# Output projection and feed-forward opening: order of the loads on the transfer queue, and place of one copy

**Trace summary.** The page is one execution under the profiler, slowest core; times in us unless marked ns, Lnnn a source line. Parts: engine busy times, 40 slices in busy tenths (PEclk is TensorE's granted clock), DMA queues, the critical chain, the costliest instruction groups (busy, mean ns, idle before and its releaser), DMA issues. The chain is left out here.

```text
span 2807.5 us, 39696 instructions
## 1 busy us (share of the span) xinstructions
PE 2511.9 (89%) x13948; PEld 2279.7 (81%) x13948; DVE 1904.6 (68%) x3630; ACT 1313.0 (47%) x2480; POOL 320.3 (11%) x346
## 2 busy tenths in 40 slices
PE   5999999995669996999795969879999999999998
PEld 4899989995557775888784758679999998888887
DVE  6689879984768886766553434377888775566464
ACT  4465434442558884465343303255555554333342
POOL 0120000004720002111101323200000000000000
PEclk7999999997879997898798989999999999999999
DMA  3353523436710003232324575545547556546474
GB/s 116 124 178 118 176 96 111 137 117 169 207 48 12 12 12 118 78 108 79 108 84 171 194 220 177 205 156 173 173 143 236 162 158 202 165 158 217 153 243 144
DMA packets 337120, 396.85 MB, mean 141 GB/s; under 512 B 28800, under 2 KB 274432, under 8 KB 331968
## 3 DMA queue, kind: packets, MB, share of 16 engines
q1 hardware_dynamic: 303408, 371.72, 41.3%
q10 hardware_dynamic: 33552, 23.04, 2.5%
HBM read 269.38 MB, written 124.55 MB: 140 GB/s over the span
## 5 line engine op out<-in xcount | busy, mean ns | idle before, releaser
L389 PE MATMUL proj_ps<-x_hi,win_hi 128*128 128x384 f32 x1064 | 363.9, 342 | 35.4 <-DVE win_lo L573 22.0
L389 PE MATMUL proj_ps<-x_lo,win_hi 128*128 128x384 f32 x1064 | 361.1, 339 | 0.0
L389 PE MATMUL proj_ps<-x_hi,win_lo 128*128 128x384 f32 x1064 | 361.0, 339 | 0.0
L2481 PE MATMUL ff_ps<-ffx_hi,w_hi 128*128 128x384 f32 x896 | 303.4, 339 | 22.8 <-DVE ffx_lo L2557 9.3
L2481 PE MATMUL ff_ps<-ffx_hi,w_lo 128*128 128x384 f32 x896 | 302.1, 337 | 0.0
L2481 PE MATMUL ff_ps<-ffx_lo,w_hi 128*128 128x384 f32 x896 | 301.8, 337 | 0.0
L2877 PE MATMUL ff_ps<-w_hi,hid_lo 128*128 128x512 f32 x672 | 261.4, 389 | 0.0
L2877 PE MATMUL ff_ps<-w_lo,hid_hi 128*128 128x512 f32 x672 | 261.4, 389 | 0.0
L2877 PE MATMUL ff_ps<-w_hi,hid_hi 128*128 128x512 f32 x672 | 261.4, 389 | 0.0
L389 PEld LDWEIGHTS proj_ps<-x_hi,win_hi 128*128 128x128 f32 x1064 | 204.0, 192 | 40.0 <-DVE x_lo L577 22.8
L2958 DVE TENSOR_TENSOR hid_lo<-hid_raw,hid_hi 128x1024 fp32r<-128x1024 f32 x84 | 102.8, 1224 | 180.0 <-ACT hid_hi L2887 180.0
(11 more groups left out here) (305 smaller groups left out, 5565.4 us busy)
## 6 DMA issues: line engine op xcount, KB each, us to landing
s_hq_s<-ff_stage SPq DMA_DIRECT2D x32, 1344.0 KB, 6.2
hid_raw<-s_hq_s SPq DMA_DIRECT2D x84, 512.0 KB, 4.3
win_raw<-in_w_in SPq DMA_DIRECT2D x38, 1024.0 KB, 5.4
w_raw<-in_w_ff_in SPq DMA_DIRECT2D x32, 1024.0 KB, 5.5
pack_in<-s_dn_s SPq DMA_DIRECT2D x24, 1024.0 KB, 7.0
w_raw<-in_w_ff_out SPq DMA_DIRECT2D x16, 1024.0 KB, 7.1
w_part<-in_w_ff_out SPq DMA_DIRECT2D x16, 1024.0 KB, 7.0
s_gate_s<-proj_stage SPq DMA_DIRECT2D x32, 384.0 KB, 6.0
```

Of the source, the lines that this page charges most:

```text
L389: mm = pe.matmul(out, w[:, q, k], x[:, q, k], start=k == 0 and first == 0, stop=k == KH - 1 and first == 2)
L2481: mm = pe.matmul(out, w[:, q, k], x[:, q, k], start=fresh and k == 0 and first == 0, stop=k == KH - 1 and first == 2, skip_group_check=not ...
```

**Old kernel.**

| what | before |
|---|---|
| median of 3 runs | 2807.98 us |
| profiled execution | 2809.34 us, span 2807.5 us |
| TensorE busy (matmul) | 2511.9 us, 89% |
| VectorE, ScalarE, GpSimd busy | 1904.6, 1313.0, 320.3 us |
| stage start, 1670.0 to 1683.5 us | TensorE 0.00 us busy, transfers at 317 GB/s |
| 1742.6 to 1754.6 us (a steady tile) | TensorE 12.00 of 12.00 us busy, granted clock 1.00 |
| 1754.6 to 1803.2 us | TensorE 35.17 of 48.60 us busy, granted clock 0.89 |
| 1840.4 to 1875.0 us (opening of the feed-forward) | TensorE 20.56 of 34.60 us busy, granted clock 0.90 |
| 1875.0 to 2053.0 us | TensorE 178.00 of 178.00 us busy |
| load of 512 KB into `merged_in`, issue to landing | 4.2 us least, 5.5 median, 13.7 longest |
| load of 1 MB of `w_ff_in`, issue to landing | 5.5 us median |

**Task.**

```python
merged = sigmoid(g_a) * (attn_out @ w_attn_branch) + sigmoid(g_b) * (dn_out @ w_dn_branch)
x = x + rms_norm(merged @ w_out, ln1_post_g)
hid = jnp.square(jax.nn.relu(rms_norm(x, ln2_pre_g) @ w_ff_in))
x = x + rms_norm(hid @ w_ff_out, ln2_post_g)
```

**Change tried.** A merged tile is asked for one step earlier in the queue, ahead of the residual of the tile before it; the residual of tile 0 goes behind the loads of `w_out`. The opening's loads, which were issued in one go behind the residual of tile 8, are issued in four parts: a block of weights behind the residual of tile 7, two quarters of the tokens each behind the residuals of tiles 8 and 9, and a block of weights behind that of tile 10. On ScalarE, the opening's split number 5 comes ahead of the copy and store of the last turned tile.

```diff
--- before.py
+++ after.py
@@ -2115,28 +2115,32 @@
         sp.dma_start(gains[1][:], io["ln2_pre_g"][0].partition_broadcast(P)).then_inc(s["const_in"], 16)
         sp.dma_start(ident[:], io["ident"]).then_inc(s["const_in"], 16)
 
-        def load(u, t):
-            row, tok = bass.ds(t, 1), bass.ds(t * P, P)
-
+        def load_merged(u, t):
             sp.wait_ge(s["m_lo"], t + 1)
-            sp.dma_start(mt[:, u].rearrange("p k t -> p (k t)"), io["m_s"][row].rearrange("a p k t -> p (a k t)")).then_inc(m_in[u], 16)
-
+            sp.dma_start(mt[:, u].rearrange("p k t -> p (k t)"), io["m_s"][bass.ds(t, 1)].rearrange("a p k t -> p (a k t)")).then_inc(m_in[u], 16)
+
+        def load_residual(u, t):
             sp.wait_ge(s["h_done"], t + 1)
-            sp.dma_start(xt[u][:], io["x"][tok, :]).then_inc(x_in[u], 16)
-        load(0, 0)
+            sp.dma_start(xt[u][:], io["x"][bass.ds(t * P, P), :]).then_inc(x_in[u], 16)
+        load_merged(0, 0)
         for k in range(KD):
             sp.dma_start(raw[:, k], io["w_out"][k * P:(k + 1) * P, :]).then_inc(raw_in[k], 16)
-        load(1, 1)
-        with sp.Fori(1, NT // 2 - 2) as i:
+        load_merged(1, 1)
+        load_residual(0, 0)
+        with sp.Fori(0, NT // 4) as i:
             for u in range(2):
-                load(u, i * 2 + u)
-        for t in range(NT - 4, NT):
-            load(t % 2, t)
-            if t == NT - 4:
+                load_merged(u, i * 2 + (u + 2))
+                load_residual(1 - u, i * 2 + (u + 1))
+        for t in range(NT // 2 + 1, NT):
+            if t + 1 < NT:
+                load_merged((t + 1) % 2, t + 1)
+            load_residual(t % 2, t)
+            if t == NT - 5:
                 sp.wait_ge(s["w_lo"], KD)
                 for u in range(2):
                     sp.wait_ge(stored[u], 32 * (NT // 4 + 1))
-                seam["opening_loads"](sp)
+            if t >= NT - 5 and t < NT - 1:
+                seam["opening_load"](sp, t - (NT - 5))
 
     def gpsimd(pool):
         pool.sem_inc(s["m_lo"], 2)
@@ -2269,9 +2273,9 @@
         seam["token_weight_hi"](act, 2)
         act.wait_ge(s["post_normed"], NT + 2)
         seam["token_weight_hi"](act, 3)
-        store(act, 1, LAST)
         act.wait_ge(s["pre_sq"], NT)
         seam["token_weight_hi"](act, 5)
+        store(act, 1, LAST)
 
     def vector(dve):
         dve.sem_inc(s["h_done"], 2)
@@ -2419,11 +2423,15 @@
     def load_w(sp, u, f):
         sp.dma_start(raw[:, u].rearrange("p k f n -> p k (f n)"), io["w_ff_in"].rearrange("(k p) n -> p k n", p=P)[:, :, bass.ds(f * 256, 256)]).then_inc(w_in[u], 16)
 
-    def opening_loads(sp):
-        load_w(sp, 0, 0)
-        for quad in (X11, X12, X21, X22):
-            load_x(sp, 0, quad)
-        load_w(sp, 1, 1)
+    def opening_load(sp, n):
+
+        if n == 0:
+            load_w(sp, 0, 0)
+        elif n < 3:
+            for quad in ((X11, X12), (X21, X22))[n - 1]:
+                load_x(sp, 0, quad)
+        else:
+            load_w(sp, 1, 1)
 
     def sync(sp):
         def store(u, j, f, half):
@@ -2682,7 +2690,7 @@
                     follow["opening_lo"](dve, q)
         steps(dve, step)
         hidden_sums(1, 2 * NJ - 1)
-    seam |= {"opening_loads": opening_loads, "token_weight_hi": token_weight_hi, "token_weight_lo": token_weight_lo, "early_sums": early_sums}
+    seam |= {"opening_load": opening_load, "token_weight_hi": token_weight_hi, "token_weight_lo": token_weight_lo, "early_sums": early_sums}
     return {"sync": sync, "tensor": tensor, "scalar": scalar, "vector": vector, "acc": acc, "s": s, "stored": stored, "count": count}
```

**Forecast.** TensorE, busy for the whole 12.00 us of a steady tile, was taken as the bound, so only its holes could be won: 12 + 1.8 + 4.5 + 1.3, some 19 us, or 2789 us, between 2783 and 2799.

**Outcome.** New time over old: 0.9948, so faster.

| what | before | after |
|---|---|---|
| median of 11 runs of each | 2810.26 us | 2794.82 us |
| lowest to highest | 2785.16 to 2819.73 us | 2784.66 to 2801.45 us |
| profiled execution, its span | 2809.34 us, 2807.5 us | 2789.06 us, 2787.2 us |
| first load of the stage issued at | 1670.93 us | 1661.16 us |
| from there to TensorE's resuming with the feed-forward's second block ("the stage") | 204.02 us | 193.60 us |

The ratio of after to before is 0.9948, 95% interval 0.9925 to 0.997: faster by 0.5%, some 15 us, with an interval of 8 to 21 us. The two profiled spans differ by 20.3 us, but the table takes that apart: 9.77 us of it lie ahead of the stage, where the change touches no instruction; the part behind is the same to 0.1 us. The stage itself is 10.42 us shorter (204.02 - 193.60).

A forecast was written before the change was run, and what follows sets the result against it.

The forecast's parts named there:

- Hole: Before the turn of tile 7: 10.5 to 13 of TensorE's 13.4 us wait go, called 12 us.
- Clock: Turn and products behind the 13.4 us wait, slow at a lower clock, return to steady-tile times: 1.8 us more.
- Stage's start: At the stage's start the residual no longer stands before the weights: 0.5 MB at 317 GB/s, held to about 1.3 us.
- The end: Split 5 ahead is ready about when product 3 ends: 4 to 5 us with the next block's sums, counted as 4.5.

**Why the prediction was right, and where its sum was not.**

The forecast was 2789 us, 19 us less than before (its four terms add up to 19.6), with a range of 2783 to 2799; the median came to 2794.8, the ratio of 0.9948 stands for about 15 us, and the stage that the change touches became 10.4 us shorter in the traces. The direction, the place and the main mechanism were right; the size was too large.

**Main cause, shown.** In the kernel before, TensorE stood idle for 13.4 us before the turn of tile 7 (the turn is its transposition of a finished tile), since the merged tile 9 was issued behind 5 MB of the feed-forward's opening loads and took 12.15 us to land. After the change it stands behind 1 MB, lands in 6.9 us, and the wait is 2.1 us. With the opening's loads spread and nothing else changed, the wait was 2.05 us and the stage 7.65 us shorter; with the rest of the change kept and the loads in one go, it was gone, with 4.05 us before the next turn in its place. So either the spread or the earlier asking takes most of the hole away.

**Hole: forecast 12 us back, measured 8.3.** That tile 9 would land in 5 to 8 us and leave a wait of 0 to 3 us was right (6.9 and 2.1). By its own rows it should have put 10.2 to 13.2 us, not 10.5 to 13, which leaves its 12 as it is. What failed was the step that only the merged tiles had to be followed: "Tile 10, behind the token quarters, has until about 1797 and should make it". It did make it, but the stores did not. ScalarE's store of tile 6 landed after 11.45 us, where the stage's stores had taken 4.0 to 6.3 us before the change. It ran beside the token quarters (the feed-forward's loads of turned tokens) on SyncE's queue, with the transfer engines busy all the time, and VectorE could not write tile 8 into that buffer before. That put 2.0 and 1.0 us before the turns of tiles 8 and 9: 5.1 us of waits are left of 13.4. When 1.5 MB of the quarters were issued one tile later, the delay moved from one store to the next, and the waits went from 2.0 and 1.0 us to 0 and 3.1. In the kernel before, that collision could not show: the store of tile 6 was issued at 1801.11 us, at the end of the hole, when the loads were done, and landed in 4.0 us.

The Trainium skill, DMA: Bandwidth & Descriptors, section "Issuing engines are not separate DMA queues", says that transfers started by different engines run on the same 16 transfer engines and interleave. The trace agrees: a store on ScalarE's own queue went from 4.00 to 11.45 us beside loads of SyncE's.

**Clock: forecast 1.8 us back, measured none.** The slow turn and products behind the old hole were counted as gone with it. But the products behind the remaining wait of 2.1 us ran at a granted clock of 0.87 and took 13.6 us instead of 11.8; between the turns of tiles 0 and 10, waits left out, the kernel took 119.7 us before and 120.2 after. That the clock fell because of the wait is not shown: in the kernel with the spread alone a wait of 2.05 us at the same place was followed by a clock of 1.00.

**Stage's start: forecast 1.3 us, measured 0.6 and not the change's.** The time from the first load to the first product fell from 12.6 to 12.0 us; but with the spread alone, which keeps the old order of the residual and `w_out`, it was 11.9, and the four kernels with the new order lay between 11.7 and 12.2. Nothing can be put down to the new order there.

**The end: forecast 4.5 us, measured 2.3.** The feed-forward's split number 5 was put ahead of ScalarE's copy of the last turned tile, so that TensorE's last product of the first block need not wait for it. That did what was forecast, 4.9 us: with it put back, the piece from the last turn to TensorE's resuming with the second block went from 9.9 to 14.8 us. But the piece before it, from the turn of tile 10 to that of tile 11, grew by 2.6 us, in the kernel with the split put back as well. There ScalarE's copy of the turned tile 10, whose one buffer had to be stored first, waited 2.5 us for tile 9's store: it was issued 1.2 us before the turn of tile 10 and took 5.9 us, where before it had been issued 2.8 us ahead of that turn. In the run with 1.5 MB of the quarters issued one tile later it was issued 2.8 us ahead again, the copy did not wait, and the piece took 20.0 us as before the change. From the copy's start to the turn of tile 11 it was 17.84 to 17.86 us in five of the six kernels (18.86 in the one with the spread alone), while the copy started 2.11 to 4.87 us after the turn of tile 10. So the copy's later start is the whole of the 2.6 us, and its wait for the store 2.5 of them. What made that store late no run isolated.

The sum: 8.3 (waits) - 0.8 (clock and the first products) + 0.6 + 2.3 = 10.4 us of the stage. The rest of the measured 15 us is within the interval of the ratio (8 to 21 us), and the code ahead of the stage, which is the same, alone differed by up to 15.5 us between executions (1661.2 to 1676.7 us). The runs of one kernel differ with TensorE's clock: after the change the shortest, 2784.66 us, had a mean granted clock of 0.948, one of 2800.87 us had 0.937. How much of the 15 us beyond the stage's 10.4 is such clock, and how much the change's, is not shown.

**What to carry to other kernels.**

When loads are moved out of a transfer's way, follow every transfer that shares the engines in the new place, stores above all: a store that frees a buffer is as much on the path as the load that fills one. A hole that lands on the operand of tile t shrinks by a whole tile's time when that operand is asked for one step sooner, so count slack in tile times before spreading anything. Where one stage is changed and the rest of the kernel varies by more than the gain, compare the stage between the same events of two traces, and take the runs' ratio as the check.

**What was not expected of the hardware.**

A short wait of TensorE was followed by the lower clock in some kernels and not in others. In the changed kernel a wait of 2.12 us before the turn of tile 7 was followed by a stretch at a granted clock of 0.87 (13.6 us instead of 11.8). With the split put back (a wait of 1.99 us there) and with 1.5 MB of the token quarters issued one tile later (2.27 us) it was 0.87 as well. But a wait of 2.05 us in the kernel with the spread alone was followed by a turn 11.85 us later, at a granted clock of 1.00 (windows view, kernel with the spread alone):

```profile
1786.00:1797.80 11.80, 11.80 (x56) 9.85 (x57) 4.88 (x5) 3.12 (x4) 3.68 (x4) 1.00 0.56 184
```

The wait of 2.00 us before the turn of tile 8 in the changed kernel itself was followed by 1.00 as well (1797.4 to 1809.4 us). The length of the wait alone does not decide it.
